# Loading a decoder layer's weight stream by 2 MB DMAs with rows of 16 KB in place of 1 MB halves of these rows

## The chip, the cores and the metric

The kernel runs on the 8 cores of one Trainium2 chip. Each core has its own copy of its inputs in memory and its own program run; no core talks to another. The metric is the device time in microseconds of the slowest core. The profile shows one execution, and its page is that of the slowest core (core 2).

## The reference

A decoder layer on 256 tokens of width 2048, all in float32: two attention mixers side by side, a gated merge, an output projection, and a gated embedding term. Cut to what matters:

```python
h = _rms(x, norm_g[i])
proj = h @ w_in[i]                    # split into queries, keys, values, gates
o_nsa = _nsa_mixer(...) * jax.nn.silu(nz)      # compressed, selected and window keys
o_dsa = _dsa_mixer(...) * jax.nn.silu(dz)      # indexer, top-64 keys per query
y = jax.nn.sigmoid(mg_nsa) * (o_nsa @ w_up_nsa[i]) + jax.nn.sigmoid(mg_dsa) * (o_dsa @ w_up_dsa[i])
x = x + y @ w_out[i]
x = x + (p[i] @ w_ple_proj[i]) * jax.nn.sigmoid(_rms(x, ple_norm_g[i]) @ w_ple_gate[i])
```

## The kernel before

A core computes 64 tokens and half of the output's 2048 columns. Its work is a walk over one stream of weights in 143 chunks (N_CHUNKS), in the order of the list BLOCKS: small (1 chunk), iq 8, nq 8, kc 4, nz 8, mg0 8, ks 4, c1 4, c2 4, dq 8, dk 4, dz 8, kw 4, mg1 to mg3 8 each, un0, ud0, un1, ud1 4 each (all but small from the array w_common), out0 and out1 8 each (w_out), ple 1 (w_ple), ga 8 and gb 5 (w_gate). A chunk is [128 partitions, 2048] float32, 1 MB with 8 KB a partition (the gate chunks are 768, 512 or 256 KB, the small one 832 KB). So chunk 0 is small, kc is 17 to 20, dk 57 to 60, w_common ends with 112, out0 begins at 113, ple is 129 and the gates are 130 to 142.

In memory, w_common and w_out hold two chunks side by side: a row of 16 KB for each partition, whose first 8 KB belong to one chunk and the last 8 KB to the next. One chunk's load takes one half of 128 such rows.

SBUF holds a ring of RING = 11 chunks (line 112); chunk c lies in slot c % 11. SyncE issues the loads in the order of the stream (line 283). Ahead of chunk c, from the 12th on, it waits until c - 10 chunks are used. Each slot has a semaphore "landed"; a load adds 16 to it. TensorE waits for chunk c in chunk() (line 846 returns the slot) by the count of landings in the slot, runs the block's matmuls, and adds 1 to chunk_used with the last one of a chunk (line 868 in own()). For most blocks own() runs: 8 matmuls of 512 columns a chunk. The four key blocks kc, ks, dk and kw run through every(): ScalarE rounds a chunk to fp32r (high_parts, line 409, which waits for the landing), VectorE subtracts it (low_parts, line 704), and TensorE runs three matmuls for each piece (lines 887 to 889), so these chunks take TensorE longer. The small chunk is used at lines 923 and 930, compress() uses c1 and c2 at line 903.

Four x tiles of 512 KB are issued ahead of the stream on the same queue, and ScalarE issues three small loads. The output is stored by SyncE after the gb block.

Of the kernel before, what the change touches and what calls it, by code (L numbers as in the profile page):

```python
# [25 lines left out]
P = 128  # L26
# [34 lines left out]
CHUNK = 4 * N  # L61

BLOCKS = [("small", 1), ("iq", 8), ("nq", 8), ("kc", 4), ("nz", 8), ("mg0", 8), ("ks", 4), ("c1", 4), ("c2", 4),
          ("dq", 8), ("dk", 4), ("dz", 8), ("kw", 4), ("mg1", 8), ("mg2", 8), ("mg3", 8),
          ("un0", 4), ("ud0", 4), ("un1", 4), ("ud1", 4), ("out0", 8), ("out1", 8), ("ple", 1), ("ga", 8), ("gb", 5)]
START, END = {}, {}
N_CHUNKS = 0
# [1 line left out]
    START[_name], END[_name] = N_CHUNKS, N_CHUNKS + _n  # L69
    N_CHUNKS += _n  # L70
N_COMMON = START["out0"] - 1
RING = 11

GATES = {"ga": (slice(0, 384), (2,) * 8), "gb": (slice(384, N), (4, 4, 4, 2, 2))}

# [22 lines left out]
VISITS = {MG_FIRST + MG_STEP * j + d: (j, v) for j in range(HG) for v, d in ((1, 0), (2, 1), (3, 3), (4, 4))}  # L98


def build(nc, x_t, vec_d, p_t, w2_d, w_small, w_common, w_out, w_gate, w_ple, out):
    ctx = ExitStack()

    def sb(name, shape, stack=None, dtype=F32):
        return (stack or ctx).enter_context(nc.sbuf_tensor(name, shape, dtype))

    def sem(name):
        return ctx.enter_context(nc.semaphore(name))

    with ctx:  # L110
        with ExitStack() as raw:
            ring = sb("ring", [P, RING, CHUNK], raw)

        w_lo = sb("w_lo", [P, RING, CHUNK], None, F32R)
        x_own = sb("x_own", [P, KD, OWN])
# [11 lines left out]
        w2 = sb("w2", [P, 2, 2, DH])  # L127
# [102 lines left out]
        vec_in, p_in, w2_in, stored = (sem(n) for n in ("vec_in", "p_in", "w2_in", "stored"))  # L230
        landed = [sem(f"landed{s}") for s in range(RING)]
        chunk_used = sem("chunk_used")
# [23 lines left out]
            return (TURN[name] + t) % NACC  # L256

        sources = {0: w_small}
        for c in range(N_COMMON):
            sources[1 + c] = w_common[c // 2][:, (c % 2) * CHUNK:(c % 2 + 1) * CHUNK]  # L260
        for i in range(16):
            sources[START["out0"] + i] = w_out[i // 2][:, (i % 2) * CHUNK:(i % 2 + 1) * CHUNK]
        sources[START["ple"]] = w_ple[0]
        at = 0
        for name, (cols, kts) in GATES.items():
# [8 lines left out]
        @block.sync  # L274
        def _(sp):
            for c in range(4):
                sp.dma_start(hT[:, 4 * c:4 * c + 4, :], x_t[c].rearrange("p (k t) -> p k t", t=T)).then_inc(x_in[c], 16)
            for c in range(N_CHUNKS):
                if c >= RING:

                    sp.wait_ge(chunk_used, c - RING + 1)
                src = sources[c]
                sp.dma_start(ring[:, c % RING, 0:src.shape[-1]], src).then_inc(landed[c % RING], 16)

            for n, name, half in ((0, "ga", 0), (0, "ga", 1), (1, "gb", 0)):
                cols = GATES[name][0]
                sp.wait_ge(out_ready, n + 1)
                sp.dma_start(out[:, half * N + cols.start:half * N + cols.stop],
                             g_t[half * OWN:(half + 1) * OWN, cols]).then_inc(stored, 16)
            sp.wait_ge(stored, 64)  # L290
# [88 lines left out]
        def _(act):  # L379
# [21 lines left out]
            def high_parts(name, chunks):  # L401

                for i in chunks:
                    c, n = START[name] + i, SPLIT[name] + i
                    act.wait_ge(landed[c % RING], 16 * (c // RING + 1))
                    if n >= HI:
                        before = KEY_BLOCKS[(n - HI) // KEY_CHUNKS]
                        act.wait_ge(chunk_used, START[before] + (n - HI) % KEY_CHUNKS + 1)
                    s.activation(w_hi[:, i % HI, :], ring[:, c % RING, :], ACT.Copy).then_inc(w_rounded, 1)  # L409
# [54 lines left out]
            for r in range(2):  # L464
                for e in range(2):
# [5 lines left out]
                    s.activation(rel[:, e, :], aux[b][:, :], ACT.Relu).then_inc(drained[b], 1)  # L471

            high_parts("kc", (0, 1))
            block_out("nq", [(q_nat[0][:, :, :], 0, N, HG)])
            high_parts("kc", (2, 3))
            turned(BT, T_NQ, qT[0][:, :, :], aux[BT][:, :].rearrange("p (j n) -> p j n", j=HG))
            for t in range(TT):
# [5 lines left out]
            def merge_gate(n):  # L483
                b = bank_of(f"mg{n}")
                act.wait_ge(chunk_used, END[f"mg{n}"])
                s.activation(mg_t[n][:, :], acc[b][:, :], ACT.Tanh, scale=half_rstd_x[:, 0:1]).then_inc(acc_out[b], 1)

            high_parts("ks", (0, 1))

            act.wait_ge(dsa_step, 2)  # L490
# [8 lines left out]
            src = aux[BO][0:NBP, :].rearrange("p (a n) -> p a n", a=2)  # L499
# [56 lines left out]
            for name, (cols, _) in GATES.items():  # L556
                act.wait_ge(chunk_used, END[name])
                s.activation(g_t[:, cols], acc[bank_of(name)][:, 0:cols.stop - cols.start], ACT.Tanh, scale=half_rstd[:, 0:1]).then_inc(g_tanh, 1)
# [6 lines left out]
        def _(dve):  # L565
# [266 lines left out]
            for n, (cols, _) in enumerate(GATES.values()):  # L832
                dve.wait_ge(g_tanh, n + 1)
                v.scalar_tensor_tensor(out=g_t[:, cols], in0=g_t[:, cols], scalar=1.0, in1=ple[:, cols], op0=ALU.add,
                                       op1=ALU.mult).then_inc(g_step, 1)
                dve.wait_ge(g_step, n + 1)
                v.tensor_tensor(g_t[:, cols], g_t[:, cols], x2[:, 0, cols], ALU.add).then_inc(out_ready, 1)
# [3 lines left out]
        def _(pe):  # L841
            mm = nc.tensor

            def chunk(c):
                pe.wait_ge(landed[c % RING], 16 * (c // RING + 1))
                return ring[:, c % RING, :]

            def acc_free(name, t=0):
# [12 lines left out]
            def own(name, src, kts, hook=None, per=None, width=N):  # L861

                o, kt = acc_free(name), 0
                for i, n in enumerate(per or (2,) * (kts // 2)):
                    w = chunk(START[name] + i)
                    for k in range(n):
                        for half in range(2):
                            e = mm.matmul(o[half * OWN:(half + 1) * OWN, 0:width], src[:, kt, :],  # L868
                                          w[:, (2 * k + half) * width:(2 * k + half + 1) * width], start=(kt == 0),
                                          stop=(kt == kts - 1))  # L870
                        kt += 1
                    e.then_inc(chunk_used, 1)
                    if hook:
                        hook(i)
# [19 lines left out]
            def compress(kv, name):  # L894

                pe.wait_ge(xf_ready, 4 * (kv + 1))
                pe.wait_ge(xf_pad, 1)
                o = acc_free(name)
                for i in range(CLEN // 8):
                    w = chunk(START[name] + i)  # L900
                    for k in range(8):
                        pos, tile = 8 * i + k, k % 4
                        e = mm.matmul(o[tile * NBP:(tile + 1) * NBP, 0:HID], xf[:, kv, pos, :], w[:, k * HID:(k + 1) * HID],  # L903
                                      start=(pos < 4), stop=(pos >= CLEN - 4))
                    e.then_inc(chunk_used, 1)
# [9 lines left out]


            w = chunk(0)
            o = acc_free("small")
            for t in range(TT):
# [5 lines left out]
            for kt in range(KD):  # L925
                if kt % 4 == 0:
                    pe.wait_ge(own_ready, kt // 4 + 1)
                for half in range(2):
                    at = kt * SMALL + ID + half * SMALL_OWN
# [215 lines left out]
CORES = 8  # L1145


def _side_by_side(chunks):

    return np.ascontiguousarray(chunks.reshape(-1, 2, P, CHUNK).transpose(0, 2, 1, 3).reshape(-1, P, 2 * CHUNK))  # L1150


def _chunks(w, per):

    return w.reshape(-1, per, P, w.shape[1]).transpose(0, 2, 1, 3).reshape(-1, P, CHUNK)
# [77 lines left out]
```

## Time and profile before

| what | value |
|---|---|
| median of 3 runs | 448.88 us (448.8 to 449.97) |
| profiled execution | 448.64 us |
| its span, slowest core (core 2) | 446.9 us |
| spans of the eight cores | 443.6 to 446.9 us |
| TensorE busy | 384.5 us (86%) |
| VectorE, ScalarE, GpSimd busy | 111.2, 87.3, 18.6 us |
| DMA, whole span | 147.55 MB, mean 330 GB/s |

The span runs from the first to the last instruction of a core; the time of an execution is 1.7 us longer. The slices row of an engine gives its busy share in tenths for 40 equal slices of the span, some 11.2 us each. The DMA row is the mean busy share of the core's 16 DMA engines. A queue's row gives its packets, its MB and the time of its packets as a share of 16 engines' time in the stretch. A row of a tile in memory that is copied to one partition is one packet here; a completion is a packet of a few bytes.

### The profile page before, as it was taken

Reading aid. Unit: us, or ns where it says so; the run is one execution under the profiler, and the core shown is the slowest. Engines: PE = TensorE matmul, PEld = TensorE weight load, DVE = VectorE, ACT = ScalarE, POOL = GpSimd, SP = SyncE. Lnnn points to the kernel's source line nnn. Section 1 sums busy time; section 2 is a strip of 40 time slices with the busy share of each in tenths; the row PEclk is TensorE's granted clock in tenths of the full one; section 3 lists DMA queues with packets and bytes.
Section 4 is the critical chain, followed back from the end, with each engine's and each line's share of the span. In section 5 each row is a group of like instructions: output and inputs, shape, how many; then the busy total and the mean of one; then the engine's idle time right before and its main releaser. Section 6 shows DMA issues by size and latency. Waiting matters only on the chain.

```text
span 446.9 us, 4685 instructions; the slowest of 8 cores (443.6 to 446.9 us)
## 1 busy us (share of the span) xinstructions
PE 384.5 (86%) x1965; PEld 195.4 (44%) x1965; DVE 111.2 (25%) x231; ACT 87.3 (20%) x151; POOL 18.6 (4%) x49
## 2 busy tenths in 40 slices
PE   0599997999999999999999999999976567676665
PEld 0594332885335874257737844434411112121223
DVE  3914206454012211053125232223101010010101
ACT  3704114111122311143133123233100000000000
POOL 3001000100400001001010010000000000000010
PEclk9999887688888888889999999999999999999999
DMA  7999999999999999999999999999999999999995
GB/s 213 333 336 344 334 345 345 326 340 324 342 336 345 342 348 329 333 344 330 340 345 344 342 324 343 342 334 344 342 342 334 319 347 334 342 342 343 337 315 162
DMA packets 21941, 147.55 MB, mean 330 GB/s; under 512 B 2592, under 2 KB 2976, under 8 KB 5408
## 3 DMA queue, kind: packets, MB, share of 16 engines
q1 hardware_dynamic: 21408, 146.84, 97.4%
q10 hardware_dynamic: 512, 0.42, 0.4%
q8 instruction: 15, 0.25, 0.2%
q14 instruction: 6, 0.05, 0.0%
HBM read 146.99 MB, written 0.26 MB: 330 GB/s over the span
## 4 chain that ended last, share of the span: by engine, by line
PE 55%; DMA 33%; issue 4%; DVE 3%; ACT 3%; SPq 1%; POOL 0%; DVEq 0%; ACTq 0%
PE acc L868 23%; DMA ring<-in_w_common 11%; PE acc L887 8%; PE acc L889 7%; PE acc L888 7%; DMA ring<-in_w_out 7%; DMA ring<-in_w_ple 7%; DMA ring<-in_w_gate 5%; PE acc L923 3%; DMA ring<-in_w_small 3%; PE aux_s L1040 2%; PE acc L903 1%; ACT prob L525 1%; DVE w_lo L704 1%; ACT w_hi L409 1%
## 5 line engine op out<-in xcount | busy, mean ns | idle before, releaser
L868 PE MATMUL acc<-ring,h_own 128*64 128x512 f32 x576 | 144.8, 653 | 0.0
L868 PEld LDWEIGHTS acc<-ring,h_own 128*64 128x64 f32 x576 | 41.2, 147 | 81.9 <-issue 81.8
L887 PE MATMUL acc<-w_hi,hT_hi 128*128 128x512 f32 x128 | 54.8, 428 | 4.1 <-DVE w_lo L704 4.1
L889 PE MATMUL acc<-w_lo,hT_hi 128*128 128x512 f32 x128 | 54.0, 422 | 0.0
L888 PE MATMUL acc<-w_hi,hT_lo 128*128 128x512 f32 x128 | 54.0, 422 | 0.0
L704 DVE TENSOR_TENSOR w_lo<-ring,w_hi 128x2048 fp32r<-128x2048 f32 x16 | 36.6, 2292 | 54.5 <-ACT w_hi L409 54.4
L868 PE MATMUL acc<-ring,yT 128*64 128x512 f32 x128 | 31.0, 604 | 15.5 <-DMA ring<-in_w_out 15.4
L868 PE MATMUL acc<-ring,oT 128*64 128x512 f32 x128 | 30.5, 602 | 14.3 <-DMA ring<-in_w_common 14.3
L409 ACT ACTIVATE w_hi<-ring 128x2048 fp32r<-128x2048 f32 x16 | 30.5, 1914 | 50.2 <-PE acc L889 40.9
L887 PEld LDWEIGHTS acc<-w_hi,hT_hi 128*128 128x128 f32 x128 | 26.8, 210 | 13.5 <-issue 8.0
L888 PEld LDWEIGHTS acc<-w_hi,hT_lo 128*128 128x128 f32 x128 | 26.9, 210 | 5.5
L889 PEld LDWEIGHTS acc<-w_lo,hT_hi 128*128 128x128 f32 x128 | 26.8, 209 | 5.7
L923 PE MATMUL acc<-ring,hT 128*128 128x64 f32 x64 | 13.9, 422 | 15.9 <-DMA ring<-in_w_small 15.9
L868 PEld LDWEIGHTS acc<-ring,oT 128*64 128x64 f32 x128 | 8.3, 136 | 35.7 <-DMA ring<-in_w_common 18.6
L868 PEld LDWEIGHTS acc<-ring,yT 128*64 128x64 f32 x128 | 8.0, 136 | 35.9 <-DMA ring<-in_w_out 21.2
L868 PE MATMUL acc<-ring,x2T 128*64 128x384 f32 (+1 forms) x128 | 16.3, 388 | 7.4 <-DMA ring<-in_w_gate 7.4
L923 PEld LDWEIGHTS acc<-ring,hT 128*128 128x128 f32 x64 | 13.7, 332 | 15.9 <-DMA ring<-in_w_small 15.9
L868 PEld LDWEIGHTS acc<-ring,x2T 128*64 128x64 f32 x128 | 7.5, 136 | 15.7 <-DMA ring<-in_w_gate 8.4
L800 DVE SCALAR_TENSOR_TENSOR mg_t<-mg_t,acc 128x512 f32<-128x512 f32 x4 | 2.7, 687 | 44.8 <-PE acc L868 44.8
L388 ACT ACTIVATE yT<-aux_t 128x512 f32<-128x512 f32 x2 | 1.2, 597 | 50.6 <-PE aux_t L912 50.6
L811 DVE TENSOR_SCALAR x<-acc 128x512 f32<-128x512 f32 x2 | 1.4, 692 | 37.9 <-PE acc L868 37.9
L553 ACT ACTIVATE ple<-acc 128x512 f32<-128x512 f32 x1 | 0.6, 597 | 44.9 <-PE acc L868 44.9
(192 smaller groups left out, 250.9 us busy)
## 6 DMA issues: line engine op xcount, KB each, us to landing
ring<-in_w_common SPq DMA_DIRECT2D x112, 1024.0 KB, 21.3
ring<-in_w_out SPq DMA_DIRECT2D x16, 1024.0 KB, 32.0
ring<-in_w_gate SPq DMA_DIRECT2D x8, 768.0 KB, 28.9
hT<-in_x_t SPq DMA_DIRECT2D x4, 512.0 KB, 8.7
ring<-in_w_gate SPq DMA_DIRECT2D x3, 512.0 KB, 24.0
ring<-in_w_ple SPq DMA_DIRECT2D x1, 1024.0 KB, 31.7
ring<-in_w_small SPq DMA_DIRECT2D x1, 832.0 KB, 12.7
ring<-in_w_gate SPq DMA_DIRECT2D x2, 256.0 KB, 19.5
```

Source lines behind the costliest of these rows:

```text
L409: s.activation(w_hi[:, i % HI, :], ring[:, c % RING, :], ACT.Copy).then_inc(w_rounded, 1)
L525: s.activation(prob[:, br, :], prob[:, br, :], ACT.Exp, bias=neg_mx[:, br:br + 1], accum_out=rowsum[:, br + 1 if br < 2 else 3:br + 2 if b ...
L704: v.tensor_tensor(w_lo[:, slot, :], ring[:, slot, :], w_hi[:, i % HI, :].bitcast(F32), ALU.subtract).then_inc(w_split, 1)
L800: v.scalar_tensor_tensor(out=g, in0=g, scalar=1.0, in1=acc[b][:, :], op0=ALU.add, op1=ALU.mult).then_inc(acc_out[b], 1)
L811: v.tensor_scalar(x2[:, pr, :], acc[b][:, :], 0.5, None, ALU.mult).then_inc(x2_ready, 1)
L868: e = mm.matmul(o[half * OWN:(half + 1) * OWN, 0:width], src[:, kt, :], w[:, (2 * k + half) * width:(2 * k + half + 1) * width], start=(kt ...
L887: mm.matmul(o[t][:, :], high, w_hi[:, i % HI, cols], start=(kt == 0), stop=False)
L888: mm.matmul(o[t][:, :], low, w_hi[:, i % HI, cols], start=False, stop=False)
L889: e = mm.matmul(o[t][:, :], high, w_lo[:, slot, cols], start=False, stop=(kt == KD - 1))
L903: e = mm.matmul(o[tile * NBP:(tile + 1) * NBP, 0:HID], xf[:, kv, pos, :], w[:, k * HID:(k + 1) * HID], start=(pos < 4), stop=(pos >= CLEN ...
L923: mm.matmul(o[:, t * ID:(t + 1) * ID], hT[:, kt, t * P:(t + 1) * P], w[:, kt * SMALL:kt * SMALL + ID], start=(kt == 0), stop=(kt == KD - 1))
L1040: e = mm.matmul(aux[b][half * OWN:(half + 1) * OWN, out_cols], stationary[:, half * OWN:(half + 1) * OWN], moving[half], start=starts[0], ...
```

## The change

The pairs (2, 3), (4, 5) and so on to (126, 127) are each loaded by one DMA of 2 MB, with rows of 16 KB, into two neighbouring slots; all other chunks are loaded alone. RING becomes 12, so that a pair, whose first chunk is even, always lies in two neighbouring slots. SyncE waits ahead of a pair until both slots are free. A pair counts as one landing on the semaphore of its first slot; LANDING tells for each chunk which semaphore and which count to wait for. In memory w_common and w_out become one flat array, w_stream: a pair is 2 MB of 128 rows of 16 KB, one after the other, and chunks 1 and 128 have rows of 8 KB. The pairs' rows are built on the host before the launch. The number of bytes, the matmuls, and their order are the same.

```diff
@@ -69,7 +69,22 @@
     START[_name], END[_name] = N_CHUNKS, N_CHUNKS + _n
     N_CHUNKS += _n
 N_COMMON = START["out0"] - 1
-RING = 11
+RING = 12
+PAIRED = range(2, N_COMMON + 16, 2)
+LOADS = [(c, 2 if c in PAIRED else 1) for c in range(N_CHUNKS) if c - 1 not in PAIRED]
+
+
+def _landings():
+
+    count, of = [0] * RING, {}
+    for first, n in LOADS:
+        count[first % RING] += 1
+        for c in range(first, first + n):
+            of[c] = (first % RING, 16 * count[first % RING])
+    return of
+
+
+LANDING = _landings()
 
 GATES = {"ga": (slice(0, 384), (2,) * 8), "gb": (slice(384, N), (4, 4, 4, 2, 2))}
 
...
@@ -256,10 +271,11 @@
             return (TURN[name] + t) % NACC
 
         sources = {0: w_small}
-        for c in range(N_COMMON):
-            sources[1 + c] = w_common[c // 2][:, (c % 2) * CHUNK:(c % 2 + 1) * CHUNK]
-        for i in range(16):
-            sources[START["out0"] + i] = w_out[i // 2][:, (i % 2) * CHUNK:(i % 2 + 1) * CHUNK]
+        for c in range(1, 1 + N_COMMON + 16):
+            at = (c - 1) * P * CHUNK
+            n = 2 if c in PAIRED else 1
+            if c - 1 not in PAIRED:
+                sources[c] = w_stream[at:at + n * P * CHUNK].rearrange("(p n) -> p n", p=P)
         sources[START["ple"]] = w_ple[0]
         at = 0
         for name, (cols, kts) in GATES.items():
@@ -275,12 +291,13 @@
         def _(sp):
             for c in range(4):
                 sp.dma_start(hT[:, 4 * c:4 * c + 4, :], x_t[c].rearrange("p (k t) -> p k t", t=T)).then_inc(x_in[c], 16)
-            for c in range(N_CHUNKS):
-                if c >= RING:
-
-                    sp.wait_ge(chunk_used, c - RING + 1)
-                src = sources[c]
-                sp.dma_start(ring[:, c % RING, 0:src.shape[-1]], src).then_inc(landed[c % RING], 16)
+            for c, n in LOADS:
+                if c + n > RING:
+
+                    sp.wait_ge(chunk_used, c + n - RING)
+                src, slot = sources[c], c % RING
+                dst = ring[:, slot:slot + 2, :].rearrange("p c n -> p (c n)") if n == 2 else ring[:, slot, 0:src.shape[-1]]
+                sp.dma_start(dst, src).then_inc(landed[slot], 16)
 
             for n, name, half in ((0, "ga", 0), (0, "ga", 1), (1, "gb", 0)):
                 cols = GATES[name][0]
@@ -402,7 +419,8 @@
 
                 for i in chunks:
                     c, n = START[name] + i, SPLIT[name] + i
-                    act.wait_ge(landed[c % RING], 16 * (c // RING + 1))
+                    slot, count = LANDING[c]
+                    act.wait_ge(landed[slot], count)
                     if n >= HI:
                         before = KEY_BLOCKS[(n - HI) // KEY_CHUNKS]
                         act.wait_ge(chunk_used, START[before] + (n - HI) % KEY_CHUNKS + 1)
@@ -842,7 +860,8 @@
             mm = nc.tensor
 
             def chunk(c):
-                pe.wait_ge(landed[c % RING], 16 * (c // RING + 1))
+                slot, count = LANDING[c]
+                pe.wait_ge(landed[slot], count)
                 return ring[:, c % RING, :]
 
             def acc_free(name, t=0):
@@ -1145,9 +1164,12 @@
 CORES = 8
 
 
-def _side_by_side(chunks):
-
-    return np.ascontiguousarray(chunks.reshape(-1, 2, P, CHUNK).transpose(0, 2, 1, 3).reshape(-1, P, 2 * CHUNK))
+def _paired_rows(chunks):
+
+    chunks = np.ascontiguousarray(chunks)
+    for c in PAIRED:
+        chunks[c - 1:c + 1] = chunks[c - 1:c + 1].transpose(1, 0, 2).reshape(2, P, CHUNK)
+    return chunks.reshape(-1)
 
 
 def _chunks(w, per):
@@ -1198,8 +1220,8 @@
         gains = [np.concatenate([g[own], g[other]]).reshape(KD, P) for g in (np.asarray(norm_g[0]), np.asarray(ple_norm_g[0]))]
         halves.append({
             "x_t": np.ascontiguousarray(xt.reshape(4, P, 4 * T)), "gains": gains, "w_small": np.ascontiguousarray(small),
-            "w_common": _side_by_side(np.concatenate([parts[name] for name, _ in BLOCKS if name in parts], axis=0)),
-            "w_out": _side_by_side(np.concatenate([_chunks(wo[:, own], 2), _chunks(wo[:, other], 2)], axis=0)),
+            "w_stream": _paired_rows(np.concatenate([parts[name] for name, _ in BLOCKS if name in parts]
+                                                    + [_chunks(wo[:, own], 2), _chunks(wo[:, other], 2)], axis=0)),
             "w_gate": gate_blocks(np.concatenate([wg[own, own], wg[other, own]], axis=0)),
             "w_ple": np.ascontiguousarray(_chunks(wp[:, own], 2)),
         })
@@ -1218,8 +1240,8 @@
             "x_t": h["x_t"],
             "vec": np.ascontiguousarray(np.concatenate(rows, axis=0).T),
             "p_t": np.ascontiguousarray(p[tokens].T.reshape(2, P, OWN).transpose(1, 0, 2).reshape(P, 2 * OWN)),
-            "w2": w2, "w_small": h["w_small"], "w_common": h["w_common"],
-            "w_out": h["w_out"], "w_gate": h["w_gate"], "w_ple": h["w_ple"],
+            "w2": w2, "w_small": h["w_small"], "w_stream": h["w_stream"],
+            "w_gate": h["w_gate"], "w_ple": h["w_ple"],
         })
 
     nc = bacc.Bacc("TRN2", target_bir_lowering=False, num_devices=CORES)
```

## Rows read from the trace of the kernel before

**Rows 1.** The page, slices of the span and queues of the slowest core

```profile
PE   0599997999999999999999999999976567676665
...
DMA  7999999999999999999999999999999999999995
GB/s 213 333 336 344 334 345 345 326 340 324 342 336 345 342 348 329 333 344 330 340 345 344 342 324 343 342 334 344 342 342 334 319 347 334 342 342 343 337 315 162
...
q1 hardware_dynamic: 21408, 146.84, 97.4%
```

**Rows 2.** Busy time by stretch: stretch, engines, TensorE clock, DMA share, GB/s

```profile
core 2: us, PE busy (x) PEld busy (x) DVE busy (x) ACT busy (x) POOL busy (x), PEclk, DMA share, GB/s
...
60.00:325.00 265.00, 260.06 (x1313) 141.19 (x1313) 76.36 (x148) 66.27 (x113) 12.55 (x22) 0.89 1.00 339
325.00:415.00 90.00, 60.26 (x282) 18.03 (x280) 6.22 (x10) 1.19 (x2) 0.00 (x0) 1.00 1.00 338
```

**Rows 3.** What TensorE waited for in the whole span

```profile
PE acc L923 <- DMA ring<-in_w_small: 15.9, 1, 15.9
PE acc L868 <- DMA ring<-in_w_out: 15.4, 15, 2.0
PE acc L868 <- DMA ring<-in_w_common: 14.3, 13, 1.8
PE acc L868 <- DMA ring<-in_w_gate: 7.4, 10, 1.5
PE acc L887 <- DVE w_lo L704: 4.1, 2, 3.1
PE acc L868 <- DMA ring<-in_w_ple: 0.8, 1, 0.8
```

**Rows 4.** The chain that ended last, from 405 us: start, length, what

```profile
416.82 1.95 PE acc L868 x8
...
418.79 22.45 DMA ring<-in_w_gate
...
441.28 2.02 PE acc L868 x32
```

**Rows 5.** 190 to 250 us: ScalarE's wait for landings, rounding L409, subtraction L704

```profile
ACT w_hi L409 <- DMA ring<-in_w_common: 2.3, 3, 1.4
...
L409 ACT ACTIVATE w_hi<-ring x8: 1900/1914/1924, 192.7 to 247.1; 128x2048 fp32r<-128x2048 f32 x8
...
L704 DVE TENSOR_TENSOR w_lo<-ring,w_hi x8: 2292/2293/2293, 194.7 to 249.1; 128x2048 fp32r<-128x2048 f32 x8
```

**Rows 6.** Loads of line 283: whole span; then issue to landing in 97:108 and 350:385 us

```profile
L283 SPq DMA_DIRECT2D ring<-in_w_common x112: 327/328/3094, 3.9 to 331.9; - x112
...
DMA to landing us min/median/max: 7.6/7.8/10.3
...
DMA to landing us min/median/max: 31.4/31.8/33.1
```

**Rows 7.** What SyncE's queue waited for

```profile
SPq L283 <- PE acc L889: 98.4, 16, 11.4
```

**Rows 8.** Packets in 60:410, 420:436, 440:442.5 us of core 2, then 420:436 of core 3

```profile
DMA packets 16248, 118.45 MB, mean 338 GB/s; under 512 B 1802, under 2 KB 1802, under 8 KB 1802
...
q1 hardware_dynamic: 16232, 118.22, 99.6%
...
DMA packets 1012, 5.20 MB, mean 325 GB/s; under 512 B 113, under 2 KB 113, under 8 KB 1011
...
q1 hardware_dynamic: 1011, 5.18, 100.1%
...
DMA packets 280, 0.47 MB, mean 187 GB/s; under 512 B 40, under 2 KB 161, under 8 KB 280
...
q1 hardware_dynamic: 280, 0.47, 58.1%
...
DMA packets 1044, 5.11 MB, mean 319 GB/s; under 512 B 116, under 2 KB 116, under 8 KB 1043
```

More of the change, by code:

```diff
@@ L98, with build @@
 VISITS = {MG_FIRST + MG_STEP * j + d: (j, v) for j in range(HG) for v, d in ((1, 0), (2, 1), (3, 3), (4, 4))}
-def build(nc, x_t, vec_d, p_t, w2_d, w_small, w_common, w_out, w_gate, w_ple, out):
+def build(nc, x_t, vec_d, p_t, w2_d, w_small, w_stream, w_gate, w_ple, out):
     ctx = ExitStack()
```

## The prediction

> **What bounds the kernel now.** I read the slices of the page first. The row of the DMA engines stands at 9 tenths or more from the second slice to the last but one, and the GB/s row stays near 340; TensorE stands at 9 until slice 29 and at 5 to 7 after it [rows 1]. The table by stretch says the same more finely: the DMA share is 1.00 from 60 to 415 us, at 338 to 339 GB/s, while TensorE is busy for 260.06 of 265 us up to 325 us and for 60.26 of 90 us after it [rows 2]. So the sixteen DMA engines never rest. The program loads 146.84 MB on SyncE's queue [rows 1]; its span is the time to push these bytes through, a start, and an end.
>
> The waits of TensorE show where this binds. It waits 15.9 us for the first chunk, 4.1 us for VectorE's split, and 37.9 us (15.4 + 14.3 + 7.4 + 0.8) in 39 waits for w_out, gate, ple and 13 chunks of w_common [rows 3]. The stream's order gives these 13 their place: w_common ends with chunk 112, so they are 100 to 112, after some 325 us; before that TensorE waits for no landing but the first. The end of the chain has the same form: a load issued at 418.79 us lands 22.45 us later, then come 2.02 us of matmuls [rows 4], and ScalarE, VectorE and the store. Nothing in the chain after the last landing is touched by the change. TensorE's clock is not at issue: it is granted 0.89 in 60 to 325 us and 1.00 later, where the DMA wait is [rows 2].
>
> Thus a cut in TensorE's or ScalarE's work would be worth nothing; a higher rate of the stream is worth its whole share; and a lower one costs its whole share. The question is only what rows of 16 KB do to that rate, and whether the coarser landings make somebody late.
>
> **The change part by part.**
>
> *Latency of a chunk.* There are 63 pairs, chunks 2 to 127; chunk 1, chunk 128, the ple and the gate chunks stay single. A MB takes 1.05 MB / 339 GB/s = 3.09 us. The first chunk of a pair now counts as landed with the second, so up to 3.09 us later; the second is not later. Until 325 us TensorE waits for no landing, so the chunks lie there ahead of it. The nearest thing to a late one is the dk block, where ScalarE's rounding waits for landings 2.3 us in 3 waits [rows 5]. Its chunks are 57 to 60. 57 is a second half, so it comes no later; 58 comes 3.1 us later, and rounding (1.91 us) and subtraction (2.29 us) then follow [rows 5]. TensorE takes some 6.2 us over a chunk of such a block (SyncE waits 98.4 us in 16 waits for them [rows 7]), which covers 4.2 us of the two steps and 2 us of the delay, and the rest is what ScalarE was ahead: 0 to 1 us. All of it falls before 325 us, where the stream and not TensorE is late at the end. After 325 us TensorE needs 8 matmuls, some 1.95 us, a chunk against 3.09 us a landing [rows 4]: after a pair it works 3.9 us and then waits for the next pair, which comes 6.2 us after the first. It loses nothing by the end: the last pair, 126 and 127, is done 3.9 us after it lands, so chunk 128, which lands 3.1 us after the pair, is done 0.8 us later than now, and the ple chunk finds TensorE free again. I take 0.
>
> *The order of issue.* Before, chunk c is issued when c - 10 chunks are used, so chunk c + 1 one chunk later. Now the pair is issued when c + 2 - 12 = c - 10 are used: the first at the same moment, the second earlier, by one chunk of TensorE. That is what the twelfth slot pays for; without it the pair would have to wait for a chunk more. So no load is issued later than now. This matters where the queue runs thin. In 97 to 108 us, beside the kc block, the time from issue to landing falls to 7.6 us, against a median of 31.8 us in 350 to 385 us, when TensorE has used all that landed [rows 6]. 7.6 us is two chunks and a half in flight; the engines still show a share of 1.00. With the change the second of these chunks is issued one chunk of a key block (6 us) sooner. Gain now: 0, since the share is at 1.00 already. It gives cover to a faster stream.
>
> *SyncE's instructions.* 63 issues fewer, each 0.33 us (median), up to 3.1 us [rows 6]. The share of 1.00 says that SyncE is never what the stream waits for: 0. The start stays as it is: the x tiles and the small chunk are issued first, and the first matmuls wait 15.9 us for the latter [rows 3]. 0.
>
> *The rate.* Here is all of the effect. A row is one packet of the queue. From 60 to 410 us there are 16232 packets, 1802 of them under 512 B (completions), so 14430 rows, of 118.22 MB / 14430 = 8192 B. The sixteen engines spent 350 x 16 x 0.996 = 5578 us on them: 386.5 ns a row, 47.18 ns per 1000 B [rows 8]. If part of this is a fixed cost a per row, rows of 16 KB have half as many. No row of the trace shows 16 KB, so I bound a by the two stretches with shorter rows. (1) 420 to 436 us, gate chunks of 6 KB and a few of 4 KB: 1011 - 113 = 898 rows of 5768 B, 16 x 16 x 1.001 / 898 = 285.4 ns, or 49.48 ns per 1000 B. Then a = (49.48 - 47.18) / (1000/5768 - 1000/8192) = 45 ns. (2) 440 to 442.5 us, the tail: 280 - 40 = 240 rows of 1958 B, 2.5 x 16 x 0.581 / 240 = 96.8 ns, or 49.4 ns per 1000 B: a = 6 ns [rows 8]. The second stretch is not fully loaded (58.1%), so bytes may be cheaper there and 6 ns too low; the first is fully loaded, but its rows lie 64 KB apart in memory, so its price holds more than a row's fixed cost, and the same stretch of core 3 gives 319 GB/s where this core has 325 [rows 8]. Neither is a bound against a loss (below).
>
> A row of 16 KB saves a/2 per 8 KB: 0.75% with 6 ns, 5.8% with 45 ns. It acts on the 126 paired chunks, 126 x 3.09 = 389 us: 2.9 us to 22.6 us. I take a = 10 ns, near to the lower row, as the upper one is mixed with the pitch: 5 / 386.5 = 1.3%, 5.0 us. The halved number of completions (1008 packets fewer) is within this a, which counts them.
>
> **Sum.** Latency 0, issue 0, SyncE 0, rate -5.0. The profiled execution took 448.64 us (span 446.9 us and 1.7 us around it): 443.6 us. The runs' median is 0.24 us above it: 443.8 us. Within 0.3% (1.35 us) a measurement of this kernel can't be told from no change.
>
> **The rivals.**
>
> *A: the rate is not the engines' own, and stays (27%).* All is as above, but what a row no longer costs is spent waiting for memory. For it: the eight cores run the same stream, and the rate is flat over 350 us, whatever TensorE does [rows 2, 8]; core 3's gate stretch shows a spread that a fixed cost would not have. Against it: the shorter rows cost more per byte in both stretches. Time: 448.9 us, 448 to 450.
> The Trainium skill has such a rule (HBM Reference, Specifications (TRN2)): two cores share a memory domain, with about 358 GB/s for each. The measured 338 to 339 GB/s is 94% of it. If that share, less some loss, is the limit, the sum is 0; if 358 is reachable, an estimate by that page is at most 5.5% on 389 us, 20 us. The trace so far agrees with a limit near by, and does not tell which.
>
> *B: the 6 KB stretch is right, a = 45 ns (15%).* 5.8% would be 22.6 us, but the ring takes some back: a stream ahead by 5.8% would be 6 us ahead at 105 us, where a load has 7.6 to 10.3 us from issue to landing and needs some 6.2 us for its own 2 MB and, as an estimate, 2 us to begin; so the engines would idle for some 3 us there. 448.9 - 20 = 429 us, and 429 to 436 for a between 25 and 45 ns.
>
> *C: slower, the memory serves runs of 16 KB worse (18%).* Now each engine reads 16 KB at a stretch from rows 16 KB apart, so runs of whole memory; before, it skipped every other 8 KB. If the longer runs keep several engines on the same part of the memory, the rate falls. For it: the slices of the page swing from 319 to 348 GB/s under the same load [rows 1], so the memory side has a say. Against it: no stretch shows that longer rows are worse. It decides from 1 GB/s below the present rate (337 GB/s, 1.2 us); 1% is 3.9 us, 452.8 us, and 3% is 460 us.
>
> *D: the change doesn't do what it says.* The queue could cut a row of 16 KB in two packets of 8 KB; then only completions and issues are saved: as A. The 16232 packets [rows 8] would stay about the same instead of halving. It is within A's chance.
>
> **How the numbers follow.** My forecast (a between 4 and 25 ns, 436 to 447 us) has 40%, A with D 27%, B 15%, C 18%. Range: down to 434 us it takes in B's nearer half, up to 451 us it takes in A and C's first half percent: about 2 in 10 left out. Faster by over 0.3%: the forecast and B, and a little of A: 0.56. Within 0.3%: 0.28. Slower by over 0.3%: 0.16.
>
> **What would show it.** Right: the GB/s row stands at 343 to 344 between 60 and 410 us, with some 7200 packets of 16 KB in the place of the 14430; the stretches end earlier by 1.3% of their time; TensorE still waits for no landing before 320 us, and after 325 us waits half as often and as long in sum; the time after the last landing is the same 5.6 us. A: the packets halve and the rate stays at 339. B: over 350 GB/s, and a DMA share under 1.00 near 105 us. C: a rate under 337 with a share of 1.00. The forecast would be wrong in its other half if TensorE showed waits for landings before 320 us, in the dk block above all, that add up to microseconds and are still there at the end, or if the share dipped beside the key blocks.

## The result, and the profile after

Over 20 runs of each, the changed kernel has a median of 447.37 us (445.87 to 449.88) against 449.3 us (448.46 to 450.57) before: ratio 0.996, 95% interval 0.9949 to 0.9971. The medians differ by 1.9 us (1.3 to 2.3 us by the interval), where 5.0 us were forecast. A later comparison, under e14, gave 0.9992 (0.9972 to 1.0011), which can't be told from no change. The profiled execution took 449.06 us, at the slow end of its kind; its slowest core is core 0, and most cores ended 2 to 5 us earlier. Columns: span, mean granted clock.

```profile
core 0: 447.2 us, clock 0.871
core 1: 445.0 us, clock 0.874
core 2: 444.5 us, clock 0.861
core 3: 442.2 us, clock 0.862
core 4: 444.4 us, clock 0.915
core 5: 443.3 us, clock 0.914
core 6: 443.4 us, clock 0.915
core 7: 442.5 us, clock 0.908
```

The page of core 0 answers to [rows 1]: the slices of the granted clock, the DMA engines and the rate, and the queue.

```profile
PEclk9998887788888888877888888888999998899999
DMA  8999999999999999999999987999999999999995
GB/s 237 335 340 338 338 336 336 352 336 340 334 337 344 341 340 343 338 346 339 353 330 350 346 286 254 321 328 345 346 331 349 341 341 346 347 344 341 335 320 192
...
q1 hardware_dynamic: 12336, 146.84, 96.8%
```

The bytes are the same and the packets are 9072 fewer than the 21408 of before: 63 x 128 = 8064 rows and 63 x 16 = 1008 completions. So a row of 16 KB is one packet. In slices 24 and 25 the rate falls to 286 and 254 GB/s, which no slice between the start and the end of [rows 1] does.

The time of a row is read as in the prediction, from 60 to 410 us. First core 2 of the changed kernel, the core of [rows 8]; then the table by stretch of the same core, which answers to [rows 2].

```profile
DMA packets 8324, 119.53 MB, mean 342 GB/s; under 512 B 927, under 2 KB 927, under 8 KB 943
...
q1 hardware_dynamic: 8308, 119.30, 99.7%
```

```profile
60.00:325.00 265.00, 259.23 (x1293) 140.57 (x1293) 76.38 (x148) 65.69 (x112) 12.58 (x22) 0.87 1.00 342
325.00:415.00 90.00, 77.18 (x304) 23.93 (x302) 6.22 (x10) 1.88 (x3) 0.00 (x0) 0.79 0.99 341
```

350 x 16 x 0.997 = 5583 us for 119.30 MB are 383.4 ns for each 8 KB, where [rows 8] gave 386.5. In the same way the mean of the eight cores is 386.2 ns before and 383.6 ns after: 2.6 ns less per 8 KB, or 5.2 ns per row of 16 KB. On the 126 paired chunks (389 us) this is 0.67%, 2.6 us. That is half of the 5 ns of the forecast.

The mean of the eight cores has this gain in full: over the 20 executions it ends at 443.9 us (median), and the kernel before, in its 23 executions beside e1 (time 449.35 us), at 446.4 us, 2.5 us later. But the time is that of the slowest core, and this one ends 1.8 us after the mean in the changed kernel and 1.1 us after it in the kernel before. This wider spread is the 0.7 us between 2.6 and 1.9.

### The profile page after: what moved, and what is told of

It reads as the page before. It is cut to its first block, busy times and chain, and to the rows that moved or that the text cites. A ratio compares the mean times of both kernels' runs of the same rounds, so it can differ in the third digit from the quotient of the medians.

```text
span 447.2 us, 4622 instructions; the slowest of 8 cores (442.2 to 447.2 us)
## 1 busy us (share of the span) xinstructions
PE 400.7 (90%) x1965; PEld 205.7 (46%) x1965; DVE 111.2 (25%) x231; ACT 86.9 (19%) x151; POOL 18.6 (4%) x49
## 4 chain that ended last, share of the span: by engine, by line
PE 68%; DMA 27%; DVE 2%; ACT 1%; issue 1%; SPq 0%; DVEq 0%
PE acc L887 33%; DMA ring<-in_w_stream 11%; PE acc L906 8%; PE acc L907 8%; PE acc L908 8%; DMA ring<-in_w_ple 7%; DMA ring<-in_w_gate 5%; PE acc L942 3%; DMA ring<-in_w_small 3%; PE aux_s L1059 3%; PE aux_t L931 2%; PE acc L922 1%; DVE w_lo L722 1%; ACT w_hi L427 1%; PE acc L949 1%
## 5 line engine op out<-in xcount | busy, mean ns | idle before, releaser
L887 PE MATMUL acc<-ring,h_own 128*64 128x512 f32 x576 | 155.0, 691 | 0.7 <-DMA ring<-in_w_stream 0.7
L887 PEld LDWEIGHTS acc<-ring,h_own 128*64 128x64 f32 x576 | 43.1, 153 | 88.7 <-issue 85.3
L906 PE MATMUL acc<-w_hi,hT_hi 128*128 128x512 f32 x128 | 57.2, 447 | 5.1 <-DVE w_lo L722 5.1
L907 PE MATMUL acc<-w_hi,hT_lo 128*128 128x512 f32 x128 | 56.4, 441 | 0.0
L908 PE MATMUL acc<-w_lo,hT_hi 128*128 128x512 f32 x128 | 56.4, 441 | 0.0
L887 PE MATMUL acc<-ring,yT 128*64 128x512 f32 x128 | 32.2, 647 | 10.8 <-DMA ring<-in_w_stream 10.8
L906 PEld LDWEIGHTS acc<-w_hi,hT_hi 128*128 128x128 f32 x128 | 28.6, 223 | 14.9 <-issue 9.2
L887 PE MATMUL acc<-ring,oT 128*64 128x512 f32 x128 | 28.9, 605 | 3.2 <-DMA ring<-in_w_stream 3.2
L908 PEld LDWEIGHTS acc<-w_lo,hT_hi 128*128 128x128 f32 x128 | 28.5, 223 | 5.8
L703 DVE TENSOR_TENSOR junk<-k_nat 128x512 f32<-128x512 f32 x3 | 2.1, 693 | 30.9 <-ACT v_nat L415 30.9
L543 ACT ACTIVATE prob<-prob,neg_mx 128x256 f32<-128x256 f32 x12 | 6.0, 498 | 14.6 <-DVE neg_mx L777 14.6
```

Source lines behind the costliest of these rows:

```text
L543: s.activation(prob[:, br, :], prob[:, br, :], ACT.Exp, bias=neg_mx[:, br:br + 1], accum_out=rowsum[:, br + 1 if br < 2 else 3:br + 2 if b ...
L906: mm.matmul(o[t][:, :], high, w_hi[:, i % HI, cols], start=(kt == 0), stop=False)
L907: mm.matmul(o[t][:, :], low, w_hi[:, i % HI, cols], start=False, stop=False)
L908: e = mm.matmul(o[t][:, :], high, w_lo[:, slot, cols], start=False, stop=(kt == KD - 1))
```

## The experiments

Theory 1 after the result: a row has a fixed cost, two cores that share memory hide part of what longer rows save, and the coarser loads, which need two free slots at once, give some of the rest back. Rivals for the small gain: the twelfth slot, the contiguous memory, the smaller number of DMAs. The edits are cut to their main lines. Times are compared within a run's own group only; the kernel before took from 447.84 to 455.39 us in them. "ns per 8 KB" is worked out as above from the queue's row between 60 and 410 us, as a mean over the cores, unless it says otherwise.

**e1: the twelfth slot alone.**

```diff
-RING = 11
+RING = 12
```

> The kernel before with RING = 12 alone: single loads of 1 MB, rows of 8 KB. Theory 1, the gain of the change (0.4%, some 1.8 us) is in the time of a row: 0 here (448.5 to 450 us), DMA share 1.00 and 338 to 339 GB/s as before. Rival, the gain is in the twelfth slot, because some core's queue runs thin in some executions: the whole 1.8 us here (447.5 us).

Measured: 449.21 us, ratio 0.9994 (0.9985 to 1.0003); 385.6 ns per 8 KB. The slot by itself gives nothing that can be told from zero.

**e2, e3, e8: rows of 8, 4 and 2 KB, each load contiguous.** The kernel before, with each chunk's rows one after the other in memory, whole (e2), or cut in 2 or 4 pieces a partition (e3, e8); w_out likewise.

```diff
-            sources[1 + c] = w_common[c // 2][:, (c % 2) * CHUNK:(c % 2 + 1) * CHUNK]
+            sources[1 + c] = w_common[c]                                    # e2
+            sources[1 + c] = w_common[c].rearrange("q p n -> p q n")        # e3: q = 2, e8: q = 4
```

> The kernel before with each chunk's 128 rows of 8 KB one after the other in memory, in place of halves of 16 KB rows; ring, loads and waits as before. Theory 1, the length of a row counts: 0 (448.5 to 450 us), 386 ns a row. Rival, the order in memory counts, since the change also made every load contiguous: the 1.8 us come here too (447.5 us) at 341 GB/s, with rows of 8 KB.

> As the contiguous 8 KB kernel, but each chunk in 256 rows of 4 KB (two runs a partition). A fixed cost a per row shows here with the opposite sign: one more row per 8 KB, on 128 chunks. By a = 4 ns (what the change's 0.4% says): +1.0%, +4 us, 453 us. By the 10 ns that I took: +2.6%, +10 us. By the 45 ns of the gate stretch: +46 us. Theory that the memory's share sets the rate alone: 0.

> As the contiguous kernels, in rows of 2 KB (512 rows a chunk). Rows of 4 KB cost 9.4 ns more per row than rows of 8 KB (197.2 x 2 against 385 ns). If that is a plain fixed cost and nothing hides it: two more rows per 4 KB, 4 x (385/4 + 7) = 413 ns per 8 KB, +7.3% on the stream, some 480 us. If what a row costs is larger the shorter it is (memory opens a row's place anew), more than 485 us.

Measured: e2 449.63 us, ratio 1.0004 (0.9993 to 1.0015), 386.1 ns. The order in memory isn't the gain. e3 458.43 us, ratio 1.02 (1.0187 to 1.0214), 394.7 ns per 8 KB. e8 484.85 us, ratio 1.0656 (1.064 to 1.0671), 415.3 ns. The queue of one core of each, 60 to 410 us, e3 first (core 0), then e8 (core 0):

```profile
DMA packets 30101, 116.21 MB, mean 332 GB/s; under 512 B 1771, under 2 KB 1771, under 8 KB 30085
...
q1 hardware_dynamic: 30085, 115.98, 99.6%
```

```profile
DMA packets 54878, 109.19 MB, mean 312 GB/s; under 512 B 1657, under 2 KB 1657, under 8 KB 54863
...
q1 hardware_dynamic: 54863, 108.97, 98.1%
```

So one more row costs 394.7 - 386.1 = 8.6 ns between 4 and 8 KB. e8 belongs to another group, whose kernel before is 1.2% slower (454.86 us) and where rows of 8 KB took 389.7 ns (e7). Against these its three more rows cost (415.3 - 389.7) / 3 = 8.5 ns each. The times say much the same: the 128 chunks hold 1024 rows of 8 KB for each engine, so e3 adds 1024 rows and 9.1 us, 8.9 ns a row, and e8 adds 3072 rows and 30.0 us, 9.8 ns a row. With a plain fixed cost of 8.5 to 10 ns rows of 16 KB would take 4.3 to 5 ns less per 8 KB; they take 2.6 less. The cost is there, about as taken (10 ns); at 16 KB some half of it does not come back.

**e4 and e12: rows of 16 KB by two DMAs of 1 MB.** The changed kernel; a pair is loaded by two DMAs of 64 partitions each, the lower and the upper half (e4), or every other one (e12), and counts as two landings.

```diff
-                sp.dma_start(dst, src).then_inc(landed[slot], 16)
+                for half in range(2):
+                    ps = slice(half * P // 2, (half + 1) * P // 2)          # e4
+                    ps = slice(half, P, 2)                                  # e12
+                    sp.dma_start(dst[ps, :], src[ps, :]).then_inc(landed[slot], 16)
```

> The changed kernel, but each pair loaded by two DMAs of 1 MB, of 64 partitions each, with rows of 16 KB. Theory 1, the length of a row counts: as the changed kernel, 0.4% under the kernel before (447.4 us). Rival, half as many DMAs and completions is what counts: the gain is gone (449.3 us). The packets tell: 8 KB rows gone, completions as many as before.

> As the kernel with two 1 MB DMAs of 64 partitions a pair (662.9 us), but the first takes every even partition and the second every odd one. If that kernel was slow because 64 neighbouring partitions are only one half of what the engines can write to at once: back to 447 to 450 us and 16 KB rows of 766 to 775 ns. If it was slow because 64 rows give an engine only 4 each: still 600 us or more, rows of 1200 ns.

Measured: e4 662.88 us, ratio 1.4739 (1.4693 to 1.4785): by far the largest effect of the study, and one that none of the theories had. e12 445.51 us, ratio 0.9947 (0.9924 to 0.9969), 381.1 ns. The queue of core 1 of e4, then of core 0 of e12, 60 to 410 us:

```profile
DMA packets 5814, 76.21 MB, mean 218 GB/s; under 512 B 1161, under 2 KB 1161, under 8 KB 1161
...
q1 hardware_dynamic: 5803, 76.06, 100.8%
```

```profile
DMA packets 9261, 119.73 MB, mean 342 GB/s; under 512 B 1825, under 2 KB 1825, under 8 KB 1846
...
q1 hardware_dynamic: 9245, 119.50, 99.6%
```

Both kernels issue the same number of DMAs with the same number and size of rows; only which partitions stand together differs. The engines are busy all the time in e4 and move 218 to 222 GB/s on seven cores (259 on core 6 of this execution). So 64 neighbouring partitions are the cause, not 4 rows an engine. The Trainium skill (SBUF — State Buffer, "Door 1: The DMA port swizzle") says that a partition's number decides its port, and that partitions 0 to 63 reach eight of the sixteen ports; the fall to 218 GB/s, and its absence with every other partition, agree. And e12 answers the question meant for e4: with 1 MB DMAs and rows of 16 KB the gain is there (0.5%), so fewer DMAs are not needed for it.

**e7 and e13: 2 MB DMAs with rows of 8 KB.** The changed kernel, pairs and ring kept, but two runs of 8 KB a partition: 1 MB apart in memory (e7), or 512 B apart (e13). **e14** is the changed kernel once more, beside e13 on the same chip.

```diff
-                sources[c] = w_stream[at:at + n * P * CHUNK].rearrange("(p n) -> p n", p=P)
+                sources[c] = src.rearrange("(c p n) -> p c n", c=2, p=P)                    # e7
+                sources[c] = src.rearrange("(p c n) -> p c n", c=2, p=P)[:, :, 0:CHUNK]     # e13, rows padded by 512 B
```

> The changed kernel with its 2 MB DMAs, pair waits and ring of 12, but each DMA has 256 rows of 8 KB (the two chunks lie one after the other in memory). Theory 1, the length of a row is the gain: the gain of 0.4% is gone, 449.3 us, 385 ns a row. Rival, half as many DMAs and completions is the gain: 447.4 us.

> The changed kernel with its 2 MB DMAs, pair waits and ring of 12, but a partition's two runs of 8 KB lie 512 B apart in memory, so each DMA has 256 rows of 8 KB that are close together (in the earlier kernel they were 1 MB apart). If the row of 16 KB is the gain: none is left, ratio 0.999 to 1.003 against the kernel before, 8 KB rows as long as its own. If pairs in themselves cost something (the run with rows 1 MB apart was 0.66% slower): up to 1.006. If half as many DMAs, or a pair's neighbouring memory, is the gain: 0.996.

> The changed kernel once more, beside the kernel with two runs of 8 KB and on the same chip: 0.995 to 0.997 of the kernel before, rows of 16 KB some 4 ns under two rows of 8 KB, and TensorE's granted clock lower than before on some cores.

Measured: e7 458.22 us against 454.86, ratio 1.0066 (1.0038 to 1.0094). e13 449.13 us against 447.84, ratio 1.003 (1.0018 to 1.0042), 383.4 ns. e14 447.29 us against 447.84, ratio 0.9992 (0.9972 to 1.0011), 381.7 ns, with runs from 446.21 to 450.67 us where the kernel before lies between 447.28 and 448.54. Between e13 and e14 only the length of the rows differs (and the 512 B between them), and it gives 0.38%, 1.8 us, and 1.7 ns per 8 KB: theory 1's sign again. But the pair form with 8 KB rows is slower than single loads with 8 KB rows: 0.3% in e13, 0.66% in e7. So the change holds a gain, and by these two runs a loss of the same order. But e12 waits for the same pairs of slots and keeps its gain of 0.5%, so the loss is not shown to belong to the waits. Why e7 loses more than e13, with the same waits, was not tried; its rows lie 1 MB apart.

**Where pairs lose.** The stretch tables show it on core 0 of the changed kernel (profiled run; the last line is its core 1), against core 2 of the kernel before in the same stretches. Columns: the stretch and its length, busy us of TensorE, its weight loads, VectorE, ScalarE, GpSimd, then the granted clock, the DMA share, GB/s.

```profile
205.00:260.00 55.00, 55.00 (x212) 35.95 (x211) 16.69 (x12) 15.56 (x15) 2.60 (x5) 0.81 1.00 345
260.00:265.00 5.00, 5.00 (x21) 4.17 (x20) 0.98 (x1) 0.00 (x0) 0.00 (x0) 0.81 0.80 229
265.00:270.00 5.00, 5.00 (x21) 3.53 (x21) 0.00 (x0) 0.66 (x2) 0.00 (x0) 0.81 0.90 315
270.00:275.00 5.00, 5.00 (x21) 1.48 (x18) 2.07 (x3) 0.90 (x3) 1.20 (x2) 0.81 0.44 167
275.00:325.00 50.00, 50.00 (x297) 21.39 (x295) 11.22 (x57) 11.93 (x42) 0.00 (x0) 0.85 1.00 334
...
260.00:275.00 15.00, 15.00 (x59) 8.44 (x59) 2.07 (x3) 1.83 (x5) 1.20 (x2) 0.81 0.91 345
```

```profile
205.00:260.00 55.00, 55.00 (x246) 36.21 (x247) 16.65 (x11) 16.03 (x19) 1.20 (x2) 1.00 1.00 338
260.00:275.00 15.00, 14.78 (x97) 6.40 (x95) 4.05 (x17) 3.65 (x12) 1.20 (x2) 1.00 1.00 338
```

What SyncE's queue on core 0 waited for between 225 and 285 us (line 908 holds a key block's matmuls):

```profile
SPq L300 <- PE acc L908: 20.5, 2, 12.3
```

In core 0 the clock stood at 0.81 where the kernel before had 1.00, TensorE was busy without a gap and slower with the kw block, and SyncE waited up to 12.3 us for two free slots: the share falls to 0.80, 0.90 and 0.44, which is 5 x (0.20 + 0.10 + 0.56) = 4.3 us of idle engines. This core ended last, at 447.2 us. Core 1, at the same clock, dips in the same place (0.91 in 260 to 275 us, some 1.4 us idle) and ended at 445.0; cores 2 and 3 of the die, with a share of 1.00 from 60 to 325 us, at 444.5 and 442.2. The clock of these two fell to 0.79 only after 325 us, where the stream is late and TensorE waits anyway. The same dip shows in e13, cores 2 and 3 (clock 0.82 and share 0.98 in 250 to 290 us): they are the last of that run (447.8 and 446.5 us). No trace shows the kernel before with a low clock there, but the spans do. In the two changed executions with a die at 0.82 to 0.83, this die's cores have a median span of 447.1 us, where cores near 0.91 have 443.9: 3.2 us more. The kernel before has one such execution beside e1, 447.5 against 446.4 us, and one beside e12 (four cores at 0.83 to 0.88), 448.0 against 445.1 us. So single loads lose by a low clock too, 1.1 and 2.9 us; that pairs lose more is not shown.

Nor does the low clock explain the median. In 17 of the 20 changed executions no core is below 0.9, and their slowest core still stands 1.7 us off the mean of the eight. Beside their own kernels before, this spread is 2.5 against 1.2 us in e7, 1.9 against 1.1 in e13, 1.6 against 1.1 in e14 and 2.0 against 0.9 in e12; but also 1.5 against 1.1 in e2, which has no pairs. Where it comes from is open.

**e9: 4 MB DMAs with rows of 32 KB.**

```diff
-PAIRED = range(2, N_COMMON + 16, 2)
+QUADS = range(4, N_COMMON + 16, 4)
```

> The changed kernel carried on: 31 loads of 4 MB with rows of 32 KB, ring 12. For the time of a row only: if the fixed cost of 10 ns is what the change saves half of, a 32 KB row takes 2 x 766 - 10 or less (1522 ns, 345 GB/s where the share is 1.00). If a limit that all rows share has already been met, it takes 1530 to 1535 ns, 341 to 343 GB/s. The queue must run dry beside the key blocks, since four slots must be free at once: share under 0.9 there, and the time over 455 us.

Measured: 467.84 us against 454.86, from two executions; 391.9 ns per 8 KB, or 1568 ns a row, where e7's rows of 8 KB in the same group took 389.7. The slices of core 7, 100 to 350 us, show the ring running dry; the row of GB/s falls to 66 in one of them.

```profile
GB/s 96 336 309 267 322 325 325 346 315 336 330 66 336 262 322 283 320 377 351 309 334 309 273 315 322 336 325 357 322 346 325 336 333 332 336 333 336 351 322 357
...
q1 hardware_dynamic: 2685, 78.15, 95.1%
```

The time is the expected kind. The time of a row is mixed with the stretches in which the queue drains. From 330 to 410 us, where the share is 1.00, it is 386.0 ns per 8 KB against e7's 387.1, and the cores scatter by more than that (383.0 to 389.2). So a further doubling shows neither a gain nor a loss that can be told from zero.

**e5, e6, e10, e11, e15, e16: fewer cores.** The kernel before (8) and the changed one (16) launched on four cores, on one, and on two; the rest of the output is filled in and not computed. Each is one execution, without an interval.

```diff
-    for core in range(CORES):
+    for core in range(0, CORES, 2):     # e5, e6: four cores; range(1): e10, e11; range(2): e15, e16
```

> The kernel before on four cores, 0, 2, 4 and 6, so that half of the output is computed and filled in twice. If a row's time is mostly waiting for memory that two neighbouring cores share, a row of 8 KB falls from 386 ns towards 310 to 330 ns wherever the engines are busy, over 400 GB/s, and the DMA share falls under 1.00 because TensorE becomes the bound; the time is then TensorE's, 425 to 435 us. If the 386 ns are the engines' own, nothing changes: 449 us, share 1.00, 339 GB/s.

> The changed kernel on the same four cores (half of the output is computed and filled in twice). If the memory's share hides the cost of a row when all cores stream, it shows here: a row of 16 KB takes 1.3 to 1.6% less than two rows of 8 KB in the four-core run of the kernel before (some 610 to 650 ns against 620 to 660). If rows cost what they do with all cores, the difference is 0.4 to 0.5%. The time itself is TensorE's in both, within 1%.

> The kernel before on one core alone (its 64 tokens and half of the columns are computed, the rest of the output is filled with them). If the 385 ns of an 8 KB row are waiting for memory that neighbouring cores share: 310 to 330 ns where the engines are busy, over 400 GB/s, and a DMA share well under 1.00, as TensorE becomes the bound (425 to 435 us). If they are the core's own: 385 ns, 339 GB/s, share 1.00, 449 us.

> The changed kernel on one core alone (output filled in the same way). With no neighbour to share with, a row of 16 KB should take 9 to 10 ns less than two rows of 8 KB in the one-core run of the kernel before (1.3 to 1.6%), where with all cores it takes 3.6 ns less. If it is again 0.5%, sharing is not what hides the rest.

> The kernel before on two cores, 0 and 1 (their 64 tokens computed, the output filled with them). With one core alone a row of 8 KB took 322 ns, with all eight 385 ns. If these two share what limits them: 380 to 390 ns and share 1.00, 445 to 455 us. If the limit is shared more widely: 320 to 335 ns, 385 to 395 us.

> The changed kernel on the same two cores (output filled in the same way). If sharing between the two hides the rest of a row's cost: 16 KB in 763 to 770 ns, 3 to 5 ns less than two rows of 8 KB in the two-core run of the kernel before, where one core alone gains 10 ns. If two cores don't bind: 633 ns as alone.

Measured, in ns per 8 KB, for rows of 8 and 16 KB:

| cores | 8 KB rows | 16 KB rows | less, per 16 KB row | time, us |
|---|---|---|---|---|
| 1 (100 to 180 us) | 317.0 | 311.6 | 10.8 | 383.88, 382.44 |
| 2 | 384.2 | 381.3 | 5.8 | 447.85, 444.45 |
| 4 | 390.1 | 388.2 | 3.8 | 454.99, 452.69 |
| 8 | 386.2 | 383.6 | 5.2 | see above |

The one-core rows are from a stretch in which its engines are busy (share 0.996 and 0.999); first e10, then e11, then core 0 of e15 from 60 to 410 us:

```profile
DMA packets 4520, 33.02 MB, mean 413 GB/s; under 512 B 494, under 2 KB 494, under 8 KB 494
...
q1 hardware_dynamic: 4516, 32.95, 99.6%
```

```profile
DMA packets 2312, 33.69 MB, mean 421 GB/s; under 512 B 256, under 2 KB 256, under 8 KB 256
...
q1 hardware_dynamic: 2308, 33.62, 99.9%
```

```profile
DMA packets 16307, 118.85 MB, mean 340 GB/s; under 512 B 1811, under 2 KB 1811, under 8 KB 1812
...
q1 hardware_dynamic: 16291, 118.63, 99.5%
```

One core alone moves 413 GB/s; two move 340 each, as eight do. So what a row waits for beyond some 317 ns is shared between two cores, and by no more than two. Alone, a 16 KB row saves 10.8 ns, about the whole fixed cost. With the neighbour streaming it saves 5.8. These differences depend on the stretch: within 100 to 180 us alone the one-core saving per 8 KB is 7.1 ns up to 140 us and 3.5 after it, and in the same 80 us two and eight cores show none (382.8 and 383.2 ns, 386.2 and 387.3). Over 60 to 350 us in all three it is 5.9 ns on one core (324.3 and 318.4), 2.9 on two (383.8 and 380.9) and 2.3 on eight (386.2 and 383.9). So the order holds, one core saves about twice as much, and the sizes are good to a nanosecond or two. That the four cores of e5 showed full sharing was a surprise; the trace numbers them 0 to 3, so they were probably placed as neighbours, and e5 tells nothing of a core whose neighbour rests. The Trainium skill (HBM Reference, Specifications (TRN2)) says that the two cores of a domain share its bandwidth, that one streaming alone goes well above its share, and puts the share at some 358 GB/s. The first two agree; the highest measured with both cores is 342 to 343.

## Why the prediction was right or wrong

*What bounds the kernel* was right. The time went where the stream's rate went: rows of 2, 4, 8 and 16 KB gave 1.0656, 1.02, 1.0004 and 0.996 of the kernel before beside them. e1, which eases only the waits, gave nothing.

*The size of a row's cost* was about right at 10 ns: 8.5 to 9.8 ns from 2 to 8 KB, 11 to 12 ns a row with one core. The 6 ns and the 45 ns of [rows 8] did bracket it. The prediction put the 45 ns down to the pitch of the gate rows or to the spread between cores; no run tells which.

*The step that failed* is the next one: "A row of 16 KB saves a/2 per 8 KB", 5 ns and 5.0 us. Measured are 2.6 ns per 8 KB, 2.6 us. The term was mis-sized by half. Rival A said that what a row no longer costs would be spent waiting for memory; the one-core and two-core runs, single as they are, say that this happens to about half of it. I had the two as a choice between all and nothing, and the truth lies between.

*Latency of a chunk* and *the order of issue* were put at 0, and this failed too, at least on cores with a low clock. The prediction reasoned that the pair's first half is issued at the same moment as before, the second earlier, so nothing can run drier. The profiled execution shows 4.3 us of idle engines on core 0 beside kw, which is the prediction's own sign of being wrong, a share that dips beside the key blocks; and e13 is 0.3% slower than the kernel before. It looked at the thin place near kc (7.6 us from issue to landing in [rows 6]) at the clock of that trace. It held that "TensorE's clock is not at issue" and did not ask what a lower clock does to a key block, though its own [rows 2] showed 0.89 against 1.00. That the twelfth slot makes up for the pair was argued, not shown, and e1 shows only that the slot alone is worth nothing. How much of this reaches the median, and how it divides between late first halves and dry queues, stays open.

*Rival B* fell with e3 and e8 (no 45 ns). *Rival C* was wrong in sign for 16 KB: the rate rose. For 32 KB rows it doesn't show either: 386.0 ns per 8 KB against 387.1 where the queue is full. *Rival D* fell at once: the packets halved.

*The signs to look for.* "343 to 344 GB/s" was 342 on core 2 and 336 to 342 on the eight; the share held at 0.99 or more on all cores but 0; TensorE waited half as often for w_common and w_out, 12 times on core 6 against 28 in [rows 3], for 24.0 us in sum against 29.7; its wait for a landing before 320 us stayed away (5.1 us for VectorE's split on core 0, against 4.1 in [rows 3]); the tail is unchanged. From the last chunk's landing to the end of the matmuls core 6 takes 2.03 us, as in [rows 4]:

```profile
413.32 24.47 DMA ring<-in_w_gate
...
437.83 2.03 PE acc L887 x32
```

The sum had all its terms but one at 0, and none of these zeros had a size for the case that its argument failed. 5.0 us predicted, 1.9 measured: 2.4 us are the rate term, which sharing of the memory best explains, and 0.7 us the slowest core's greater distance from the mean, whose cause is open. That the change came out faster at all, as forecast, the rows' length did: e1 and e2 rule out the slot and the order in memory, and e12 the number of DMAs.

## What to carry to other kernels

Measure a row's cost on the machine as it will run, with all cores streaming: a saving seen on one core was about halved here when the neighbour shared the memory, and past 8 KB a row there is little left (0.7% of the stream). A coarser load must find its slots free at the lowest clock and beside the slowest consumer too; look at every core's DMA share, and at how far the slowest core stands off the mean, since it sets the time. Don't split a load into lower and upper partitions: the same rows in two interleaved sets ran at 342 GB/s, in two halves at 218.

## What was unexpected of the hardware

- 64 neighbouring partitions a DMA: 218 GB/s against 342 with every other partition, 662.88 against 445.51 us, with engines busy throughout.
- Two cores stream at 340 GB/s each, one alone at 413 to 421.
- A row saved is worth 8.5 to 9.8 ns between 2 and 8 KB and 5.2 between 8 and 16 KB with all cores, and 11 to 12 ns on one core for the last step.
- The changed kernel is granted a mean clock near 0.91 in most runs of its first series, where the kernel before has 0.92 to 0.93; in the profiled execution the granted clock after 325 us is 0.79 to 0.96, against 1.00 on core 2 before, and there TensorE works in bursts of two chunks. That the bursts are the cause was not tested.
